# Head pairs, a reduced LayerNorm sum and wider convolution steps in the middle of a mixer

## What was changed

The logits of the four heads are formed as two pairs instead of three and one. VectorE's convolution goes in steps: in the first 31 steps the whole of channel tile 0 (512 columns, in bank 5) with the left half of tile 1 (256 columns, accumulated in SBUF in `yv`), in the next 31 the whole of tile 2 with the right half of tile 1, and then 13 steps of tile 3 in two halves in the bank. POOL adds the channel tiles 0 to 2, VectorE adds tile 3, and the mean is one product with the ones instead of four; VectorE adds the four squares, and the variance is four products instead of sixteen. The convolution's last steps, the last attention output and the low parts change places, the inverse deviation is spread one unit earlier, and ScalarE's `gate(gB[:, 4:8])` moves behind the squares.

```diff
--- before.py
+++ after.py
@@ -169,6 +169,7 @@
         glu = sb("glu", [P, CC, PAD + T])
         bm = sb("bm", [P, 4, T])
         score, work = bm[:, 2, :], bm[:, 3, :]
+        chan_sum = work
         ring = bm
         xg = vrow[:, :, :].rearrange("p b n -> p (b n)")
         kTf = kT[:, :, :].rearrange("p g n -> p (g n)")
@@ -293,12 +294,12 @@
 
         names = """consts_ready ss_done var_ready rstd_ready h_ready cv_mm cv_ev xt_mm hhi_ready hlo_ready
             g_ready w_hi w_lo unit_mm unit_ev index_lo glu_done conv_step vt_mm vt_ev ix_mm ix_relu ix_acc
-            mask_ready conv_ready ln_mm yc_ready sq_ready lnvar_ready lnstd_ready diag_ready z_ready silu_ready s_hi s_lo
+            mask_ready conv_ready sq_sum ln_mm yc_ready sq_ready lnvar_ready lnstd_ready diag_ready z_ready silu_ready s_hi s_lo
             qk_mm lg_done nm_ready ex_done ri_ready p_ready pt_mm pt_ev pv_mm ot_ev o_hi o_lo gate_ready branch_ev
             merged m_hi m_lo wo_mm wo_ev h2_ready x2_mm x2_ev wr_ready
             rt_mm exp_in exp_out m_ready rank_mm oh_ready tab_mm tab_ready gu_half gu_mm silu_g hid_ready
             hidT_mm hidT_ev y_mm yev_a xg_mm xtev_a xtev_v idx_copy y_add hits_ready first_mm diagw_ready col_ready late_ready place_mm place_ev late_mm late_add o_ready dve_chain pool_chain
-            ys_free rows_ready xg_ready sidx_copy conv_pool order_ready""".split()
+            ys_free rows_ready xg_ready sidx_copy conv_pool order_ready part_sum""".split()
         S = {n: sem(n) for n in names}
 
         block = ctx.enter_context(nc.Block())
@@ -591,6 +592,11 @@
                     pool.wait_ge(S["lnvar_ready"], 1)
                     g.tensor_tensor(rs[:, 2, :], ss[:, 2, :], mhalf[:].to_broadcast([P, TB]), ALU.pow)\
                         .then_inc(S["lnstd_ready"], 1)
+                if u == NPROJ - 1:
+
+                    pool.wait_ge(S["conv_step"], 4 * TAPS)
+                    link(g.tensor_tensor(chan_sum, yv[:, 0, :], yv[:, 1, :], ALU.add))
+                    g.tensor_tensor(chan_sum, chan_sum, yv[:, 2, :], ALU.add).then_inc(S["part_sum"], 1)
             assert pool_taps == POOL_TAPS
             g.iota(pair_id, pattern=[[1, PAIRS // NG], [PAIRS // NG, NG]], base=0, channel_multiplier=0,
                    allow_small_or_imprecise_dtypes=True)
@@ -826,18 +832,18 @@
                                   start=(s == 0), stop=(s == b))
                 last.then_inc(S["pv_mm"], 1)
 
-            logits(0, (0, 1, 2))
+            logits(0, (0, 1))
             project(FREE0 - 1)
             fill(2)
-            logits(0, (3,))
+            logits(0, (2, 3))
             fill(14)
             steps_at = ((6, 3, 0), (3, 3, 0), (3, 3, 0), (4, 2, 1), (3, 2, 0), (0, 3, 0), (3, 3, 6), (5, 1, 0))
             for i, (b, gr) in enumerate(attn):
                 if i + 1 < len(attn):
-                    logits(i + 1, (0, 1, 2))
+                    logits(i + 1, (0, 1))
                 fill(steps_at[i][0])
                 if i + 1 < len(attn):
-                    logits(i + 1, (3,))
+                    logits(i + 1, (2, 3))
                 for s in range(b + 1):
                     transpose_probs(i, s)
                     fill(steps_at[i][1])
@@ -848,18 +854,13 @@
             def channel_mean():
 
                 pe.wait_ge(S["conv_ready"], 1)
-                pe.wait_ge(S["conv_pool"], POOL_TAPS)
-                for c in range(CC):
-                    last = mm(bank[6][:], ones[:], yv[:, c, :], start=(c == 0), stop=(c == CC - 1))
-                last.then_inc(S["ln_mm"], 1)
+                mm(bank[6][:], ones[:], chan_sum, start=True, stop=True).then_inc(S["ln_mm"], 1)
 
             def channel_variance():
 
-                pe.wait_ge(S["sq_ready"], CC)
+                pe.wait_ge(S["sq_sum"], 1)
                 for b in range(TB):
-                    for c in range(CC):
-                        last = mm(bank[7][:, b:b + 1], sT[:, c, b * P:(b + 1) * P], ones[:, 0:1],
-                                  start=(c == 0), stop=(c == CC - 1))
+                    last = mm(bank[7][:, b:b + 1], chan_sum[:, b * P:(b + 1) * P], ones[:, 0:1], start=True, stop=True)
                 last.then_inc(S["ln_mm"], 1)
 
             def spread_rstd():
@@ -889,7 +890,7 @@
                 branch_out(u, o_part)
                 if u == AO0 + 1:
                     channel_variance()
-                if u == AO0 + 4:
+                if u == AO0 + 3:
                     spread_rstd()
             pe.wait_ge(S["s_lo"], CC)
             for u in range(CO0, WO0):
@@ -1293,15 +1294,15 @@
             unit_out(31)
             probs_T(7, 3)
             attn_high(0)
+            split_hi(AO0)
             attn_high(1)
-            gate(gB[:, 4:8, :], 25)
-            split_hi(AO0)
             split_hi(AO0 + 1)
             unit_out(NPROJ - 1)
             for c in range(CC):
                 act.wait_ge(S["yc_ready"], c + 1)
                 a(sT[:, c, :], yv[:, c, :], ACT.Square).then_inc(S["sq_ready"], 1)
             split_hi(AO0 + 2)
+            gate(gB[:, 4:8, :], 25)
             split_hi(AO0 + 3)
             gate(gA[:, 0:4, :], 29)
             gate(gA[:, 4:8, :], NPROJ)
@@ -1493,34 +1494,36 @@
 
 
             HALF = T // 2
-            taps_done = [0]
-            acc = bank[5]
-
-            def conv_half(n, hf):
-
-                c, j = divmod(n, TAPS)
-                if c == CC - 1:
-                    j += POOL_TAPS
-                cols = slice(hf * HALF, (hf + 1) * HALF)
-                shifted = glu[:, c, hf * HALF + j:(hf + 1) * HALF + j]
-                out_ = acc[:, cols] if j < TAPS - 1 else yv[:, c, cols]
-                so_far = yv[:, c, cols] if c == CC - 1 and j == POOL_TAPS else acc[:, cols]
-                if n:
-                    dve.wait_ge(S["conv_step"], 2 * n + hf - 1)
-                if c == CC - 1 and j == POOL_TAPS and hf == 0:
-                    dve.wait_ge(S["conv_pool"], POOL_TAPS)
+            steps_done = [0]
+            STEPS = 2 * TAPS + (TAPS - POOL_TAPS)
+            left, right, whole_ = slice(0, HALF), slice(HALF, T), slice(0, T)
+
+            def conv_op(at_, c, j, cols, acc):
+
+                shifted = glu[:, c, cols.start + j:cols.stop + j]
+                out_ = acc if j < TAPS - 1 else yv[:, c, cols]
+                so_far = yv[:, c, cols] if c == CC - 1 and j == POOL_TAPS else acc
+                if at_ >= 2:
+                    dve.wait_ge(S["conv_step"], at_ - 1)
                 if j == 0:
                     ins = v.tensor_scalar(out_, shifted, cv[:, c, 0:1], cv[:, c, TAPS:TAPS + 1], ALU.mult, ALU.add)
                 else:
                     ins = v.scalar_tensor_tensor(out_, shifted, cv[:, c, j:j + 1], so_far, ALU.mult, ALU.add)
                 ins.then_inc(S["conv_step"], 1)
 
-            def conv_piece(taps):
-
-                for n in range(taps_done[0], taps_done[0] + taps):
-                    for hf in range(2):
-                        conv_half(n, hf)
-                taps_done[0] += taps
+            def conv_piece(steps):
+
+                for n in range(steps_done[0], steps_done[0] + steps):
+                    turn, j = divmod(n, TAPS)
+                    if turn < 2:
+                        conv_op(2 * n, 2 * turn, j, whole_, bank[5][:])
+                        conv_op(2 * n + 1, 1, j, (left, right)[turn], yv[:, 1, (left, right)[turn]])
+                    else:
+                        if j == 0:
+                            dve.wait_ge(S["conv_pool"], POOL_TAPS)
+                        for hf, cols in enumerate((left, right)):
+                            conv_op(2 * n + hf, CC - 1, POOL_TAPS + j, cols, bank[5][:, cols])
+                steps_done[0] += steps
 
             def logits_out(i, heads):
 
@@ -1546,9 +1549,9 @@
                 v.tensor_copy(oT[:, 2 * gr:2 * gr + 2, b * P:(b + 1) * P],
                               bank[7][:, 0:2 * P].rearrange("p (j n) -> p j n", j=2)).then_inc(S["ot_ev"], 1)
 
-            taps_at = ((2, 4, 2), (1, 3, 0), (4, 4, 4), (2, 4, 3), (0, 8, 1), (2, 7, 3), (3, 13, 13))
-            taps_first, taps_last = 14, 9
-            assert taps_first + sum(sum(t) for t in taps_at) + taps_last == CC * TAPS - POOL_TAPS
+            steps_at = ((1, 3, 1), (1, 2, 0), (3, 3, 2), (1, 3, 2), (0, 5, 1), (1, 5, 2), (2, 9, 9))
+            steps_first, steps_last = 10, (3, 6)
+            assert steps_first + sum(sum(t) for t in steps_at) + sum(steps_last) == STEPS
 
             def inverse_sums(i):
 
@@ -1563,22 +1566,24 @@
                         .then_inc(S["o_lo"], 1)
 
             logits_out(0, (0, 1, 2, 3))
-            conv_piece(taps_first)
+            conv_piece(steps_first)
             inverse_sums(0)
             for i in range(len(attn) - 1):
-                logits_out(i + 1, (0, 1, 2))
-                conv_piece(taps_at[i][0])
-                logits_out(i + 1, (3,))
-                conv_piece(taps_at[i][1])
+                logits_out(i + 1, (0, 1))
```

(19 more changed lines are left out.)

## What the kernel has to compute

```python
def conv_branch(u, conv_w, conv_b, ln_g, ln_b, w_o):
    a, gate = jnp.split(u, 2, axis=-1)
    v = a * jax.nn.sigmoid(gate)                      # 512 channels
    v = depthwise_causal_conv(v, conv_w) + conv_b     # 31 taps
    v = jax.nn.silu(layer_norm(v, ln_g, ln_b))        # mean and variance over the channels
    return v @ w_o

# attention, for each block of 128 queries, 8 heads of 64 in 2 key groups
logits = q . k * 64**-0.5 + bias + mask               # mask: the chosen 128 keys
o = softmax(logits) @ v
...
merged = sigmoid(gc) * (conv_branch) + sigmoid(ga) * (o @ w_attn_out)
x = x + merged @ w_out
```

## Baseline

| what | value |
|---|---|
| time, median of 3 runs | 653.98 us (652.94 to 654.46) |
| span of the profiled execution | 649.4 us |
| PE busy | 577.2 us, 89% of the span |
| VectorE (DVE) busy | 345.5 us, 53% |
| POOL busy | 295.2 us, 45% |
| 157 to 253 us: PE, DVE, ACT, POOL busy | 94.12, 89.33, 59.12, 59.18 of 96 us |

### Profiler output for the unedited kernel

How to read it: one execution, slowest core, us unless ns; L and a number is a source line. 1 busy time by engine, 2 the same in 40 slices (tenths; PEclk the granted TensorE clock), 3 DMA queues, 4 the chain that set the end, 5 groups by cost and what they waited for, 6 DMA issues and landing times.

```text
span 649.4 us, 12482 instructions
## 1 busy us (share of the span) xinstructions
PE 577.2 (89%) x4379; PEld 378.5 (58%) x4384; DVE 345.5 (53%) x856; ACT 257.3 (40%) x447; POOL 295.2 (45%) x470
## 2 busy tenths in 40 slices
PE   3899999999999999999999975897799899999981
PEld 2677788877666675877788732442344444444440
DVE  4518999999979897269423484111121122112156
ACT  6445333244755675454323102332134333333232
POOL 5334344469996421345561006553244444455431
PEclk9999999999999999899999796998799999999996
DMA  9132732622222016030439899999999999999973
GB/s 300 40 98 66 235 90 68 137 66 66 65 66 66 0 25 235 1 131 5 157 109 406 326 415 339 407 408 405 409 409 386 408 409 408 408 407 406 405 273 129
DMA packets 64611, 149.13 MB, mean 230 GB/s; under 512 B 14144, under 2 KB 30528, under 8 KB 64574
## 3 DMA queue, kind: packets, MB, share of 16 engines
q1 hardware_dynamic: 59150, 139.90, 58.1%
q0 software_dynamic: 5280, 8.22, 3.4%
q10 hardware_dynamic: 144, 0.52, 0.3%
HBM read 145.11 MB, written 12.60 MB: 243 GB/s over the span
## 4 chain that ended last, share of the span: by engine, by line
PE 59%; DVE 20%; DMA 6%; SPq 6%; issue 4%; ACT 3%; POOL 1%; DVEq 0%; POOLq 0%; ACTq 0%
PE bank L713 28%; PE bank L1031 11%; PE bank L1048 7%; DVE bm L1481 5%; DVE m L1480 4%; SPq L434 4%; DMA region<-in_w_e_down 3%; DVE conv_buf L1472 3%; PE bank L791 2%; PE bank L994 2%; PE bank L824 2%; SPq L444 1%; PE bank L812 1%; PE bank L941 1%; DMA bm<-h_rows,gi 1%
## 5 line engine op out<-in xcount | busy, mean ns | idle before, releaser
L566 POOL TENSOR_TENSOR w_part<-region,w_part 128x1024 fp32r<-128x1024 f32 (+1 forms) x52 | 109.7, 2111 | 144.9 <-ACT w_part L1114 144.9
L713 PE MATMUL bank<-h_hi,w_part 128*128 128x512 f32 (+1 forms) x528 | 173.2, 397 | 1.7 <-DVE h_lo L1430 1.7
L713 PEld LDWEIGHTS bank<-h_hi,w_part 128*128 128x128 f32 (+1 forms) x528 | 97.9, 185 | 28.5 <-issue 4.9
L713 PE MATMUL bank<-h_lo,w_part 128*128 128x512 f32 (+1 forms) x264 | 103.0, 390 | 0.0
L1808 DVE TENSOR_TENSOR mask_b<-mask_b,bank 128x128 f32<-128x128 f32 x30 | 8.6, 288 | 163.9 <-ACT mask_b L1377 108.7
L1114 ACT ACTIVATE w_part<-region 128x1024 fp32r<-128x1024 f32 (+1 forms) x52 | 48.0, 925 | 104.7 <-PE bank L713 104.5
L1031 PE MATMUL bank<-region,kT 128*32 128x256 f32 x1408 | 82.3, 386 | 7.1 <-DMA region<-in_w_e_up 4.9
L616 POOL TENSOR_TENSOR carrier<-mhalf 128x1 f32<-128x1 f32 x183 | 34.3, 205 | 110.0 <-ACT qT L1384 92.9
L1515 DVE SCALAR_TENSOR_TENSOR bank<-glu,cv,bank 128x256 f32<-128x256 f32 x196 | 78.6, 477 | 0.0
L1031 PEld LDWEIGHTS bank<-region,kT 128*32 128x32 f32 x1408 | 47.7, 112 | 48.9 <-issue 17.6
L713 PEld LDWEIGHTS bank<-h_lo,w_part 128*128 128x128 f32 (+1 forms) x264 | 49.1, 186 | 9.6
(11 more groups left out here) (293 smaller groups left out, 902.3 us busy)
## 6 DMA issues: line engine op xcount, KB each, us to landing
region<-in_w_e_down SPq DMA_DIRECT2D x22, 1024.0 KB
region<-in_w_e_gate SPq DMA_DIRECT2D x44, 512.0 KB
region<-in_w_e_up SPq DMA_DIRECT2D x44, 512.0 KB
region<-in_w_in SPq DMA_DIRECT2D x16, 1024.0 KB, 6.1
conv_buf<-in_w_e_down SPq DMA_DIRECT2D x10, 1024.0 KB
gates<-in_w_e_gate SPq DMA_DIRECT2D x20, 512.0 KB
gates<-in_w_e_up SPq DMA_DIRECT2D x20, 512.0 KB
region<-in_w_out SPq DMA_DIRECT2D x2, 2048.0 KB, 8.0
```

What stands on the lines that cost most here:

```text
L566: g.tensor_tensor(unit_part(u, 1), unit_raw(u), unit_part(u, 0).bitcast(F32), ALU.subtract)\
L713: last = mm(out_, a_parts[p], b_parts[q], start=start and x_ == 0, stop=stop and x_ == 2)
```

## On the chip

New time over old: 1.0222, so slower.

The changed kernel takes 668.40 us (median; 664.97 to 669.74) against 653.82 us: a ratio of 1.0222, with an interval of 1.0196 to 1.0248. That is 14.6 us slower. The profiled execution took 669.11 us, its span is 667.1 us against 649.4 us. One profile stands for each kernel, and the spans differ from run to run (648.7 to 653.3 us before, 663.2 to 667.7 after), so the two profiles lie 17.7 us apart, some 3 us more than the medians.

A forecast was written before the change was run, and what follows sets the result against it. TensorE and VectorE were taken to bound 154 to 254 us together. VectorE's lag of 14 us, less 3 given back, plus 1 for an addition, delays the mean about 12; 5 saved behind leave +7: 661 us, 646 to 671.

The forecast's parts named there:

- VectorE decides: Between 154 and 254 us: TensorE saves 8 us, but VectorE, 89.3 of 96 us busy, decides whether that arrives.
- the SBUF operations wait for POOL: In VectorE's convolution: operations with two SBUF inputs wait for POOL's end; two such operations had taken 3.56 us.
- every POOL instruction holds them: In the convolution: about one SBUF operation slips in per POOL instruction, some 43 steps in 90 us instead of 56.
- the rival that the prediction gave: POOL's one-input operations don't block VectorE, the convolution keeps its pace, 647 us; a faster kernel was given 0.26.
- 0.35 us had been forecast for each instruction: Beside the convolution: POOL is held some 0.35 us, the length of one SBUF operation, each time one slips in.
- The lag of VectorE: In the convolution, while POOL runs nearly without gap: VectorE falls 13 steps behind, 14 us.
- the part given back: In the rest of the convolution, where POOL is freer: 3 us of VectorE's lag come back.
- The price of a step: In the convolution: a step of 768 columns takes 1.05 us of VectorE instead of 1.2.
- The savings behind the mean: After the mean's start, which comes about 12 us later: 5 us of savings, leaving +7.
- pairs, mean and variance would save 8 us: On TensorE: pairs about 4 us over seven iterations, mean and variance 5.4 less about 1 for squares; 8 us left alone.

## Looking back

### Why the direction was right and the size wrong

**The main cause.** The change makes VectorE accumulate 256 columns of each convolution step in SBUF, an operation with two SBUF inputs (below: a narrow operation), beside a POOL that adds and subtracts tiles with two SBUF inputs of its own. When it starts with or during such a POOL instruction it is held to that one's end: 26 of 60 were, for 28.9 us together. The new steps alone, put into the kernel before, make it 2.40% slower (1.99 to 2.82), as much as the whole change (2.22%, 1.96 to 2.48); with the convolution alone put back in the bank, the changed kernel takes 0.9987 of the time before (0.9963 to 1.0011).

**That VectorE decides, and that the SBUF operations wait for POOL: right.** The prediction read this off one row of the kernel before, two operations that took 3.56 us, the second across a POOL instruction of 2.79 us, and forecast a slower kernel by 7 us. It was 14.6 us.

**That every POOL instruction holds them, one SBUF operation slipping in for each: wrong.** POOL's multiplications read one SBUF operand, and in the changed kernel they held none: the narrow operations that started during one started at least 0.76 us into it, and one ran in 0.47 us inside a multiplication of 1.74 us. With POOL's tap additions turned into one-input instructions, which leaves out the sum of POOL's taps, the narrow operations fell from 957 to 779 ns and the mean came 12.4 us earlier. There a one-input instruction did hold, but only at its start: nine narrow operations that began within its first 0.44 us ended 0.96 or 0.97 us after its start, 0.6 us before its end. So the rival that the prediction gave, that POOL's one-input operations don't block VectorE and the time is 647 us, was close in the mechanism; but the two-input ones do, and the convolution didn't keep its pace. POOL itself was hardly held: its multiplications went from 1570 to 1665 ns, where 0.35 us had been forecast for each instruction. The Trainium skill's page "SBUF — State Buffer", section "Who interferes with whom", has a VectorE instruction with two SBUF inputs contend with a GpSimd instruction that reads SBUF. For POOL's two-input instructions the traces agree over their whole length (2.29 us across a subtraction of 2.40); for its one-input instructions, which read SBUF too, they agree only for the start, and the measurement decides.

**The lag of VectorE, put at 14 us with 3 given back: the part given back is the term that failed.** At the seventh attention iteration's inverse sums, where both kernels have 61 to 62% of VectorE's convolution behind them, VectorE was 12.6 us late. The timelines before and after:

```profile
214.11 0.18 DVE L1556 RECIPROCAL ri<-sm 128x4 f32<-128x4 f32 x1 [1.94 <-ACT region L1197]
```

```profile
226.69 0.18 DVE L1559 RECIPROCAL ri<-sm 128x4 f32<-128x4 f32 x1 [3.93 <-ACT region L1198]
```

That is close to the 14 us, but partly by luck, as it was worked out from waits behind every POOL instruction. From there 3 us were to come back; instead 7 more were lost, and the convolution ended 19.6 us later (270.48 against 250.88 us). POOL has pauses there, and by count the 18 steps left before channel tile 3 do give back 2.7 us. But one tap addition and three single subtractions still held four narrow operations for 6.9 us, one of which took 2.69 us instead of 0.47, and the change moves 1.6 us of the attention output ahead of the last convolution operations. The mean started 18.6 us later, not 12.

The price of a step was right: unhindered, it starts a wide operation every 0.66 + 0.39 = 1.05 us, as forecast. So 62 steps and 26 half operations (256 columns) at 0.40 us would take 75.5 us, against 212 operations at 0.40 us, 85.0, before: a gain of 9.5 us. The waits take 28.9 us, and the difference is 19.4 us. That it meets the 19.6 so closely is luck too: with the new steps alone in the kernel before, the waits were 27.4 us, the same sum gives 17.9, and the convolution ended 15.4 us later.

**The savings behind the mean, put at 5 us: 1.4 arrived** (31.35 us from the start of the mean to the first convolution output unit, 32.71 before). The mean shrank from 3.67 to 1.45 us and the variance from 3.46 to 1.05, together 4.6 us. But TensorE stood 1.2 us for the new sum of squares and 1.4 us for a weight's low part (0.7 before), and the first two output units took 6.7 us instead of 5.5. TensorE had idled for 2.3 us ahead of the mean, and its granted clock over the first 9.6 us from the mean's start was 0.82 of 2.4 GHz on average, as the lower level of 1.2 GHz took part of the stretch; before, it was 1.00 over the first 9.2 us.

**That pairs, mean and variance would save 8 us if VectorE kept its pace: wrong.** With the convolution back in the bank nothing was left of it. The prediction set the end of the convolution against TensorE's need, but before the mean TensorE also waits for the low parts of the attention output, which VectorE forms behind the convolution. In the timeline of the kernel before they end at 253.75 us, and the mean starts at 253.84, after a wait of 1.3 us:

```profile
251.26 2.49 DVE L1562 TENSOR_TENSOR o_part<-qT,o_part 128x512 fp32r<-128x512 f32 x4
```

So VectorE ended this stretch last already before the change. With the convolution in the bank the pairs did bring the last attention product 2.6 us forward, but VectorE's work didn't shrink: the mean started when it had, 118.67 us after VectorE's index stage (the choice of the keys) against 118.68, and TensorE waited 4.0 us for it. The first output unit then took 4.59 us instead of 2.75 at a lower clock. In four kernels the granted clock from 250 to 270 us is lower the longer TensorE had waited at the mean: 1.00 without a wait (the kernel before with four taps moved to POOL), 0.93 after 1.3 us (the kernel before), 0.83 after 2.6 us (the changed kernel with the convolution in the bank and the taps moved) and 0.74 after 4.0 us (without the taps moved). So a saving on TensorE was turned into idle time, and a lower clock came with it; that the idle time causes it is argued from this order and not shown.

What stays open is whether pairs and sums are worth something with VectorE's last steps placed ahead of the last attention product. With four taps moved to POOL the kernel with them and the kernel without them came out alike, 0.9962 and 0.9969 of the time before.

### What to carry to other kernels

Before an accumulator moves from PSUM to SBUF on VectorE, count the SBUF inputs of the operation, and look what POOL runs beside it: here the same 256 columns cost 0.39 us of VectorE alone and 1.1 us more, on average, whenever a two-input POOL instruction stood in the way; a one-input one held only at its start. Sum that price over the whole stretch, not only where POOL is full. And where two engines end a stretch together, a saving on one of them is worth nothing until the other's end moves as well; here a lower clock came with the idle time that it made.

### What the hardware showed besides

- POOL's multiplication of 512 columns by one scalar took 1.57 us, while its first tap, a multiplication and an addition in one instruction of the same kind and size, took 0.76 us.
- An instruction of four columns on VectorE, the negated maximum, is held by POOL too: it took 0.64 us at 139.46 us of the changed kernel, until POOL's subtraction was over at 140.07, and 0.17 us where none ran.
- The mean's single product took 2.04 us at a granted clock of 0.50 (the level of 1.2 GHz), behind an idle time of 4.0 us of TensorE, and 1.10 us at 1.00 (2.4 GHz), behind one of 2.6 us.
